# One gelu for two groups of the first tile's dots, and next-stage U rows ahead of the first tile's last gathers

### What is the reference?

```python
# three sub-layers, then a final RMSNorm
h = h + y @ w_mix_out                      # sparse attention and gMLP, gated and merged
h = h + memory_cross_attention(...)        # 4 heads, 256 memory tokens
h = h + peer_ffn(rms_norm(h, g_peer), w_peer_q, peer_sub_keys, peer_u, peer_v)
return rms_norm(h, g_final)

def peer_ffn(hn, w_peer_q, sub_keys, peer_u, peer_v):
    # per token and head: top 16 of 128 keys in each of two halves, top 16 of their 256 sums
    ...
    u = peer_u[ec]                                   # 8 heads x 16 rows of 1024 per token
    a = gelu(jnp.einsum('btd,bted->bte', xc, u))     # one dot and one gelu for each row
    return jnp.einsum('bte,bted->btd', gc * a, peer_v[ec])
```

### Which lines change?

ScalarE takes the gelu of tile 0 after every second group, for both groups at once; VectorE counts it so. Six U rows of the next stage (and the copy of its first picks) are issued by GpSimd where the picks are ready, ahead of the last five gathers of tile 0; the other two follow tile 0's gathers. Two waits of GpSimd move: the one for all dots of tile 0 stands behind the first V row of the next stage, the one for all its row adds behind the third. V1's three buffers change places, so that the last of them is the one that lies over tile 0's V rows.

```diff
--- before.py
+++ after.py
@@ -473,7 +473,7 @@
         V0 = at("V0", [P, VG0, GE0, D], A + 16)
 
         U1 = [at(f"U1_{g}", [P, GE, D], 40.25 + 16 * g) for g in range(UG)]
-        V1 = [at(f"V1_{g}", [P, GE, D], 88.25 + 16 * g) for g in range(VG)]
+        V1 = [at(f"V1_{g}", [P, GE, D], kb) for g, kb in enumerate((104.25, 120.25, 88.25))]
         pq1 = at("pq1", [P, 2, N1 * P], 152)
         scs = [at(f"scs{i}", [P, PH, 2, KEYS], 160 + 8 * i) for i in range(N1)]
         diag1 = at("diag1", [P, 2, GE, P], 188)
@@ -730,25 +730,6 @@
                 stand(pool, picks_taken, q + 1)
 
 
-            for G in range(ALL0 + 1):
-                if G < ALL0 and G % NG0 == 0:
-                    hd = G // NG0
-
-                    at_least(pool, row0_added, (hd - 1) * TOPK)
-                    take_picks(hd, N1 + hd % 2)
-                for j in range(GE0):
-                    if G < ALL0:
-                        hd, k = divmod(G, NG0)
-
-                        at_least(pool, dots0_done, GE0 * (G - UG0) + j + 1)
-                        gather(U0[G % UG0][:, j, :], peer_u, N1 + hd % 2, k * GE0 + j, u0_loaded[G % UG0])
-                    if G:
-                        hd, k = divmod(G - 1, NG0)
-
-                        at_least(pool, row0_added, GE0 * (G - 1 - VG0) + j + 1)
-                        gather(V0[:, (G - 1) % VG0, j, :], peer_v, N1 + hd % 2, k * GE0 + j, v0_loaded[(G - 1) % VG0])
-
-
             def u_row(g, j):
                 b, k = divmod(g, NG)
                 if k == 0 and j == 0:
@@ -765,17 +746,50 @@
                     pool.wait_ge(v1_used, GE * (g - VG) + j + 1)
                 gather(V1[g % VG][:, j, :], peer_v, b % N1, k * GE + j, v1_loaded[g % VG])
 
-            for g in range(AHEAD):
-                for j in range(GE):
-                    if g == 1 and j == 2:
-
-                        pool.wait_ge(dots0_done, (ALL0 - 1) * GE0)
-                    u_row(g, j)
-            pool.wait_ge(dots0_done, ALL0 * GE0)
-            pool.wait_ge(row0_added, ALL0 * GE0)
+
+
+            picked = next((G + 2, n + 1) for G in range(ALL0) for n in range(4) if ("t1", 0) in BESIDE_DVE[G][n])
+            first_rows = [(g, j) for g in range(AHEAD) for j in range(GE)]
+
+            def rows_in_free_place(now):
+                if now == (picked[0] + picked[1] // 4, picked[1] % 4):
+                    for _ in range(GE + 2):
+                        u_row(*first_rows.pop(0))
+
+            for G in range(ALL0 + 1):
+                if G < ALL0 and G % NG0 == 0:
+                    hd = G // NG0
+
+                    at_least(pool, row0_added, (hd - 1) * TOPK)
+                    take_picks(hd, N1 + hd % 2)
+                for j in range(GE0):
+                    if G < ALL0:
+                        hd, k = divmod(G, NG0)
+
+                        rows_in_free_place((G, 2 * j))
+                        at_least(pool, dots0_done, GE0 * (G - UG0) + j + 1)
+                        gather(U0[G % UG0][:, j, :], peer_u, N1 + hd % 2, k * GE0 + j, u0_loaded[G % UG0])
+                    if G:
+                        hd, k = divmod(G - 1, NG0)
+
+                        rows_in_free_place((G, 2 * j + 1))
+                        at_least(pool, row0_added, GE0 * (G - 1 - VG0) + j + 1)
+                        gather(V0[:, (G - 1) % VG0, j, :], peer_v, N1 + hd % 2, k * GE0 + j, v0_loaded[(G - 1) % VG0])
+
+
+            for g, j in first_rows:
+                if (g, j) == (1, 2):
+
+                    pool.wait_ge(dots0_done, (ALL0 - 1) * GE0)
+                u_row(g, j)
             for g in range(NGRP):
                 for j in range(GE):
                     v_row(g, j)
+                    if (g, j) == (0, 0):
+                        pool.wait_ge(dots0_done, ALL0 * GE0)
+                    if (g, j) == (0, 2):
+
+                        pool.wait_ge(row0_added, ALL0 * GE0)
                     if g + AHEAD < NGRP:
                         u_row(g + AHEAD, j)
 
@@ -1386,13 +1400,15 @@
             soft(0)
             for G in range(ALL0):
                 hd, k = divmod(G, NG0)
-                e = k * GE0
                 if hd + 1 < PH and k == TOPK_AT + 2:
                     soft(hd + 1)
                 beside(BESIDE[G][0])
                 beside(BESIDE[G][1])
-                act.wait_ge(dots0_done, (G + 1) * GE0)
-                act.activation(gel[:, e:e + GE0], dot[:, e:e + GE0], ACT.Gelu).then_inc(gelu0_done, 1)
+                if k % 2:
+
+                    es = slice((k - 1) * GE0, (k + 1) * GE0)
+                    act.wait_ge(dots0_done, (G + 1) * GE0)
+                    act.activation(gel[:, es], dot[:, es], ACT.Gelu).then_inc(gelu0_done, 1)
                 beside(BESIDE[G][2])
                 if hd + 1 < PH and k == PROJECT_AT:
                     copy_query0(hd + 1)
@@ -1755,7 +1771,7 @@
                 dve.tensor_tensor(wgt[:, es], gel[:, es], gate[:, slot, es], ALU.mult).then_inc(signal, 1)
 
             def weigh0(G):
-                dve.wait_ge(gelu0_done, G + 1)
+                dve.wait_ge(gelu0_done, G // 2 + 1)
                 e = G % NG0 * GE0
                 weigh(N1 + G // NG0 % 2, slice(e, e + GE0), w0_ready)
 
```

### What did one profiled run look like?

The page is one execution under the profiler, slowest core; times in us unless marked ns, Lnnn a source line. Parts: engine busy times, 40 slices in busy tenths (PEclk is TensorE's granted clock), DMA queues, the critical chain, the costliest instruction groups (busy, mean ns, idle before and its releaser), DMA issues.

```text
span 1967.7 us, 18827 instructions
## 1 busy us (share of the span) xinstructions
PE 1666.2 (85%) x5944; PEld 991.4 (50%) x5944; DVE 1226.0 (62%) x3103; ACT 521.3 (26%) x1229; POOL 1040.3 (53%) x1072
## 2 busy tenths in 40 slices
PE   8999979889999997888599999777778777777876
PEld 7789857566566676556244444323233333333332
DVE  1222136686887767667766565866667666776664
ACT  2241211133565103423122222322221222212221
POOL 0000023544443444336577776677777777777773
PEclk9999989989898998988889999899998989999889
DMA  9536456987775788677799999999999999999996
GB/s 388 199 148 257 150 211 255 361 282 267 240 263 187 280 348 296 234 259 253 272 420 420 419 420 420 402 420 419 419 420 420 419 420 419 420 419 420 420 420 246
DMA packets 165843, 656.89 MB, mean 334 GB/s; under 512 B 18672, under 2 KB 18928, under 8 KB 152944
## 3 DMA queue, kind: packets, MB, share of 16 engines
q0 software_dynamic: 147456, 536.94, 70.1%
q1 hardware_dynamic: 17136, 109.31, 14.2%
q10 hardware_dynamic: 1152, 9.44, 1.3%
HBM read 653.51 MB, written 2.10 MB: 333 GB/s over the span
## 4 chain that ended last, share of the span: by engine, by line
DMA 15%; POOL 11%; PE 11%; DVE 11%; issue 5%; ACT 1%; DVEq 0%; POOLq 0%; SPq 0%; ACTq 0%
DMA V<-peer_v_dram,row_no 10%; PE bank L1171 8%; POOL U L724 6%; POOL V L724 5%; DVE U L1750 5%; DMA U<-peer_u_dram,row_no 5%; PE bank L1121 2%; DMA pw<-peer_w_dram 0%; DVE hot L1713 0%; DVE hot L1715 0%; DVE sel L1717 0%; ACT diag L1370 0%; DVE h L1770 0%; DVE hi L1686 0%; DVE sc_rest L1679 0%
## 5 line engine op out<-in xcount | busy, mean ns | idle before, releaser
L1171 PE MATMUL bank<-V,diag 128*128 128x512 f32 x1520 | 732.9, 639 | 178.9 <-DMA V<-peer_v_dram,row_no 177.0
L724 POOL DMA_INDIRECT U<-peer_u_dram,row_no x512 | 524.5, 1024 | 339.4 <-DVE dot L1750 218.8
L724 POOL DMA_INDIRECT V<-peer_v_dram,row_no x512 | 502.3, 981 | 288.2 <-DVE h L1770 141.1
L1171 PEld LDWEIGHTS bank<-V,diag 128*128 128x128 f32 x1520 | 302.9, 204 | 596.5 <-issue 355.1
L1750 DVE CUSTOM_DVE_ANT_0 U<-U,bank 128x1024 f32<-128x1024 f32 x384 | 445.6, 1216 | 143.5 <-DMA U<-peer_u_dram,row_no 143.4
L817 PE MATMUL bank<-hnT,W 128*128 128x128 f32 (+1 forms) x960 | 229.5, 399 | 6.2 <-DMA W<-w_panels_dram 5.4
L817 PEld LDWEIGHTS bank<-hnT,W 128*128 128x128 f32 x960 | 153.3, 201 | 72.7 <-issue 18.5
L1750 DVE CUSTOM_DVE_ANT_0 U<-U,hp 128x1024 f32<-128x1024 f32 x128 | 155.8, 1219 | 22.3 <-DMA U<-peer_u_dram,row_no 22.1
L1770 DVE SCALAR_TENSOR_TENSOR h<-V,wgt,h 128x1024 f32<-128x1024 f32 x128 | 163.7, 1279 | 0.3
L1417 ACT ACTIVATE gel<-dot 128x4 f32<-128x4 f32 x96 | 19.6, 205 | 499.4 <-DVE dot L1750 499.4
L729 POOL COPY row_no<-eidx 128x16 uint32<-128x16 uint32 x32 | 9.3, 290 | 255.1 <-DVE eidx L1720 255.0
(11 more groups left out here) (215 smaller groups left out, 1847.0 us busy)
## 6 DMA issues: line engine op xcount, KB each, us to landing
W<-w_panels_dram SPq DMA_DIRECT2D x84, 1024.0 KB, 7.8
pw<-peer_w_dram SPq DMA_DIRECT2D x8, 1152.0 KB, 8.3
pw<-peer_w_dram ACTq DMA_DIRECT2D x8, 1152.0 KB, 8.7
U<-peer_u_dram,row_no POOLq DMA_INDIRECT x512, 8.0
V<-peer_v_dram,row_no POOLq DMA_INDIRECT x512, 8.1
h<-x_dram SPq DMA_DIRECT2D x7, 512.0 KB, 10.0
gain<-gains_dram SPq DMA_DIRECT2D x7, 512.0 KB, 12.8
out_dram<-hp SPq DMA_DIRECT2D x4, 512.0 KB, 6.3
```

The costliest lines, as they stand in the source:

```text
L724: pool.indirect_dma_start(dst, None, table, bass.IndirectOffsetOnAxis(ap=row_no[:, slot, e:e + 1], axis=0)).then_inc(signal, 16)
L1171: mm = pe.matmul(bank[:, OUT1[i] + n, :], diag1[:, g % 2, j, :], V1[g % VG][:, j, n * 512:(n + 1) * 512], start=(k == 0 and j == 0), stop= ...
```

### How fast was the old version?

| what | value |
|---|---|
| median of three runs | 1964.02 us |
| the profiled execution: its own time / its span | 1969.42 us / 1967.7 us |
| busy: TensorE, VectorE, GpSimd, ScalarE | 1666.2, 1226.0, 1040.3, 521.3 us |
| gathers of U rows, GpSimd time each, median to landing | 512, 1024 ns, 8.0 us |
| gathers of V rows, the same | 512, 981 ns, 8.1 us |
| one row add of tile 0, VectorE (L1770) | 128 times, 1279 ns |
| one gelu of tile 0, ScalarE (L1395) | 64 times, 202 ns |
| the ScalarE table load ahead of the gelu at 864.12 us | 1.28 us |
| VectorE busy from 900 to 920 us | 18.38 us |
| DMA from 940 to 950, 950 to 960, 960 to 970 us | 112, 257, 316 GB/s |
| DMA from 970 to 980, 1020 to 1100, 1100 to 1900 us | 419, 420, 419 GB/s |

### What was expected?

The last stage, with DMA at 419 to 421 GB/s and steady gathers, was taken to keep its length, so earlier starts count. Hand-over 2 us plus paired gelu 1.5 us: 1964.0 - 3.5 = 1960.5 us, range 1955.5 to 1965.

### What happened to the run time?

New time over old: 0.997, so close to no change.

In nine runs each, the kernel before takes 1962.89 us (1959.16 to 1967.42) and the changed one 1957.18 us (1954.24 to 1958.94). The ratio is 0.997 with a 95% interval of 0.9961 to 0.9978: 5.9 us faster (4.3 to 7.7). The profiled execution of the changed kernel took 1955.61 us, with a span of 1953.9 us. The two profiled executions are 13.8 us apart because that of before (1969.42 us) was slower than all nine of its kernel's runs.

What follows compares the result with a forecast made beforehand.

Steps and rivals of the forecast that it cites:

- The last stage keeps its length: From about 970 us to the end, gathers unchanged at one every 1.24 us; each microsecond of earlier start is saved.
- The hand-over gives 2 us (1 to 4): From tile 0 to the next stage: first U row 10.4 us earlier, less five gathers and two waits; about 2 us net.
- the first U row 10.4 us earlier: At the hand-over, the first next-stage U row goes out near 947.6 instead of 957.96 us.
- five gathers behind it: Tile 0's last five gathers now follow the early U rows at the hand-over and cost 6.2 us, leaving 4.2 us.
- two waits: GpSimd at the hand-over: for tile 0's last dot, then for its last row adds, about 1.5 us each.
- The paired gelu gives 1.5 us (0 to 5): Stage beside tile 0: 32 activations and many table loads leave ScalarE, but little else waited for it; 1.5 us gain.
- The strongest way to slower: VectorE needs an odd group's gelu right after its dots; 0.15 us in 32 pairs, no hand-over gain: 1968 us; slower 0.10.

### Why was the prediction nearly right, and which term was too small?

The kernel became 5.9 us faster (4.3 to 7.7), 1962.89 to 1957.18 us. The causes are two. The paired gelu takes 24 table loads (instructions of 1.28 us ahead of an activation of another function) out of ScalarE's stream: alone it gives 2.9 us (1.2 to 4.7), and with those loads brought back nothing (ratio 1.0002). The new order of gathers, with V1's new places, keeps the DMA busier at the hand-over from tile 0 to the next stage: alone it gives 2.2 us (0.4 to 3.9). The intervals are too wide to say which is the larger. The forecast was 1960.5 us with a range of 1955.5 to 1965, and "same" (0.47) was put a little above "faster" (0.43). The time fell in the range; the gain is 0.3%, small but clear of the noise. It was forecast as 3.5 us, 2.4 us less than measured.

- **The last stage keeps its length, so what is saved ahead of it is saved in full.** This held. The DMA moves 419 to 420 GB/s from 1100 to 1900 us in all eight traces. The kernel with the new order alone moved 3.3 us' worth of bytes more in the 50 us after the next stage's first picks than the one with the pairing alone, and its last V row landed 3.6 us earlier, counted from the picks. What the pairing saves ahead of the picks came through too: 2.9 us.

- **The hand-over gives 2 us (1 to 4).** The size was near the 2.2 us measured, but partly by luck. It was reckoned by GpSimd's time: the first U row 10.4 us earlier, less 6.2 us for five gathers behind it, less 3 us for two waits. That sum is 1.2 us and not 2. The two waits turned out as pauses of 0.60 and 0.78 us, of which 0.30 each stands between any two gathers, so they cost 0.8 us and not 3: tile 0's last U row landed 6.1 us after its issue, where 8.0 to 9.8 were reckoned. GpSimd still gained little. From the start of the picks' last instruction, the gather after the second copied picks follows 43.2 us later in the changed kernel (980.65 - 937.49) and 44.3 us before (990.45 - 946.15), 1.1 us apart. The first U row went out 11.1 us earlier; five more gathers took 6.2 us and the waits 0.8, and the other 3.0 us went into slower gather issues, some of which took up to 1.96 us where most take 0.94. The forecast had no term for these. The bytes tell more than GpSimd's time: 365 to 368 GB/s in the 50 us after the picks with the new order, 333 to 345 with the old one, about 3 us. The last stage is held by the DMA: GpSimd stops for 8.0 us once (waiting for a dot near 1221 us), and the DMA still moves 420 GB/s over it from what is queued. So a gather's worth here is the idle DMA time that it fills. The early U rows did this only together with V1's new places: the whole change with the old places and both waits ahead of the V rows moved 306 GB/s in those 50 us and took as long as the kernel before (ratio 1.0002).

- **The paired gelu gives 1.5 us (0 to 5), since little else waits for ScalarE.** This term was too small. It measured 2.9 us alone, and 3.9 us (2.2 to 5.7) where ScalarE kept waiting for the dots of every group. The traces agree: in the 430 us between the fourth head's picks and the next stage's first, the kernels with fewer loads are 2.3 to 3.8 us shorter. It was argued from the busy shares of TensorE and VectorE and from the 148.6 us in which ScalarE waited for dots. Those waits were the wrong thing to price: keeping the one of every group cost nothing. The table loads, which the forecast named without pricing them, were the right one. Around 612 us of the kernel before, ScalarE's timeline shows what one gelu costs inside attention: two loads of 1.28 us for an activation of 0.20 us, ahead of an exponential that the next matmuls need.

```profile
611.02 0.60 ACT L1256 ACTIVATE pt<-bank 128x512 f32<-128x512 f32 x1
611.63 1.28 ACT L1395 ACT_TABLE_LOAD   x1
612.93 0.20 ACT L1395 ACTIVATE gel<-dot 128x2 f32<-128x2 f32 x1
613.15 1.28 ACT L1248 ACT_TABLE_LOAD   x1
614.45 0.72 ACT L1248 ACTIVATE pr<-sm,nmax 128x512 f32<-128x512 f32 x1
```

  24 loads fewer are 30.8 us of ScalarE, and 3 to 4 us of the kernel. With tile 0's gelu left out and a plain copy in its place, 57 fewer loads gave 4.3 us (2.8 to 6.1). The Trainium skill ("ScalarE: Activation LUTs", What ACT_TABLE_LOAD costs) puts the load at 1283 ns and a drain of 1380 ns beside it. The load agrees with the trace (1.28 us). The drain does not show here: the load starts 0.01 us after the activation ahead of it ends, and the gelu 0.02 us after the load.

- **The strongest way to slower: VectorE held up by 0.15 us in each of 32 pairs, 1968 us.** It did not come. (32 x 0.15 is 4.8 us, so the time for it was 1968.8.) From 450 to 930 us VectorE waits for a gelu twice, 2.7 us in all, in the changed kernel and never in the kernel before, and that is inside the gain measured.

Which of the 24 loads were on the path stays open. The loss shows over the 430 us together and not in one place: between the copies of the fifth and the sixth head's picks, the two traces with single gelus took 92.4 us each, those with paired ones 90.0 to 91.7, but that with the loads brought back 90.7. Why some gather issues take 1.96 us is open too, and other places for V1 were not tried.

### What carries over to other kernels?

Price an activation in a mixed stream by its table switches, not by its own time: here 0.2 us of gelu brought up to 2.6 us of loads, and halving the number of gelus was worth about 3 us of the kernel though ScalarE was busy a quarter of the time. Where a last stage is held by the DMA, count the bytes moved in the stretch ahead of it, since a pause of the issuing engine costs nothing while enough is queued: GpSimd stood once for 7.8 to 9.4 us in the last stage of every kernel, and in seven of eight traces the DMA stayed at 415 GB/s or more around it. And gathers that go out early pay only if those behind them can go out too: the same U rows ahead, with the first V buffer still lying over the old ones, lost some 3 to 4 us against the paired gelu alone, as GpSimd then stood 9.04 us for the last row add.

### What was not expected of the hardware?

The runs of one kernel spread over 8 us, and 3 us of such a difference can come from one stretch. Between GpSimd's copies of the third and the fourth head's picks of tile 0, in the 80 us that follow 433 us, the kernel before has a mean granted clock of 0.82 (1 is the higher of its two levels, 2.4 GHz; the lower is 1.2) and takes 82.0 us (434.72 to 516.72), while the kernel with GpSimd's order alone, which runs the same work there, has 0.85 and takes 78.9 us (433.38 to 512.30). Busy times, granted clock, DMA share and GB/s, first before, then with the new order alone, in windows rounded to whole us:

```profile
435.00:517.00 82.00, 76.92 (x312) 53.15 (x312) 64.10 (x175) 31.81 (x73) 35.52 (x33) 0.82 0.79 278
```

```profile
433.00:512.00 79.00, 73.91 (x316) 51.51 (x317) 64.13 (x176) 32.11 (x74) 35.64 (x34) 0.86 0.82 288
```

Of the eight traces, the one with paired gelus and all waits kept falls in the first group (0.83, 82.4 us), and the other five in the second (0.85 to 0.87, 78.9 to 79.6 us), whatever their change. A single trace pair could have put 3 us to either cause. The lower clock and the longer time go together; that the one causes the other is not shown.

The last V row lands late: 14.7 us after its issue in six of the eight traces and 13.0 us in two (the kernel before and the one with the loads brought back), against medians of 7.4 to 8.5 us over whole runs. In the trace of the kernel before the DMA fell to 336 GB/s for 10 us near 1255 us, after GpSimd had stood 9.17 us. The pause alone does not explain the dip: GpSimd stood 9.17 us in the trace with the loads brought back as well, and 9.36 us in two others, and none of them shows it.
